# Order of ScalarE's work in the two convolution feed-forward stages: weight rounding ahead of the convolution taps

## What was changed

In the convolution stages, ScalarE rounds the next weights before it applies the taps, in both halves of a block: for p > 1 the taps of the gate half move behind `unit(h)` (they are now called in `gate`), and for every p the taps of the value half move behind `unit(h + 1)`. VectorE's order within a block stays as it is. Apart from that, those modulation sums whose last piece is accumulated at a value-half unit are done one unit earlier on TensorE (`sums`) and on VectorE (`taken`).

```diff
@@ background()
             elif (h - FIRST[1]) % 3:
 
-                sums.setdefault(h + 2, []).append((v, half))
-                taken.setdefault(h + 3, []).append((v, half))
+                sums.setdefault(h + 1, []).append((v, half))
+                taken.setdefault(h + 2, []).append((v, half))
             else:
@@ scalar_program, ffn
                 def gate(p, key):
                     if conv:
+                        if p > 1:
+                            taps(p, 0, key, tmp(0, p % 2))
                         q.wait_ge(*on("conv", n, p, 0))
                         ac.activation(view(key), tmp(0, p % 2), ACT.Gelu_apprx_tanh).then_inc(*up(s_ac, ("gate", n, p)))
@@
                         unit(h)
-                    elif conv:
-
-                        taps(p, 0, ("up", n, p, 0), tmp(0, p % 2))
-                        unit(h)
                     elif p == 1:
@@
                     gate(p, ("up", n, p, 0))
                     if n == 1 and 2 < p < 10:
                         load(*range(6 * p + 12, 6 * p + 16))
+                    unit(h + 1)
                     if conv:
                         taps(p, 1, ("up", n, p, 1), tmp(2, p % 2))
-                        unit(h + 1)
                     else:
-                        unit(h + 1)
                         half_out(p, 1, ("up", n, p, 1))
                     high(p, ("up", n, p, 1))
```

## What the kernel has to compute

```python
def causal_dwconv(x, w, b):
    k_width = w.shape[0]                       # 3 here
    s = x.shape[1]
    xp = jnp.pad(x, ((0, 0), (k_width - 1, 0), (0, 0)))
    y = b
    for k in range(k_width):
        y = y + xp[:, k:k + s] * w[k]
    return y

def conv_ffn(h, w_up, conv_w, conv_b, w_down):
    u = causal_dwconv(h @ w_up, conv_w, conv_b)
    g, val = jnp.split(u, 2, axis=-1)
    return (jax.nn.gelu(g) * val) @ w_down

# in each of the two layers:
mod = (c_act @ ada_w[i] + ada_b[i])[:, None, :]
sh_m, sc_m, gt_m, sh_f, sc_f, gt_f = jnp.split(mod, 6, axis=-1)
...
h = rmsnorm(x, norm_g[i, 2]) * (1.0 + sc_f) + sh_f
y = conv_ffn(h, ffn_w_up[i], ffn_conv_w[i], ffn_conv_b[i], ffn_w_down[i])
x = x + gt_f * rmsnorm(y, norm_g[i, 3])
```

## The kernel as it stood

| | before |
|---|---|
| median of 3 runs | 2747.3 us (2747.05 to 2749.5) |
| profiled execution: time, span | 2747.3 us, 2745.5 us |
| PE (TensorE matmul) busy | 2659.9 us, 97% |
| DVE (VectorE) busy | 1028.6 us, 37% |
| ACT (ScalarE) busy | 1387.4 us, 51% |
| POOL (GpSimd) busy | 1973.2 us, 72% |
| chain that ended last, by engine | PE 89%, DVE 7%, ACT 2%, DMA 1% |

### Profiler output for the unedited kernel

One profiled execution on the slowest core, in us unless ns is written; L12 is line 12 of the kernel. 1 busy time (PEld: TensorE's weight loads), 2 busy tenths in 40 slices (PEclk: granted clock), 3 DMA queues, 4 the chain that ended last, 5 costly groups with the idle time before them and its releaser, 6 DMA issues.

```text
span 2745.5 us, 35973 instructions
## 1 busy us (share of the span) xinstructions
PE 2659.9 (97%) x15016; PEld 2276.4 (83%) x15016; DVE 1028.6 (37%) x1695; ACT 1387.4 (51%) x1667; POOL 1973.2 (72%) x432
## 2 busy tenths in 40 slices
PE   7899988999999999999999999999999999999998
PEld 4789976799888778888888888888878888877887
DVE  6968867443212453121124311212441131245312
ACT  3754554555544455445455444544544454455543
POOL 3677764588787748878876688787648878774885
PEclk8999989999999999999999999999999999999999
DMA  8769842365555435546553455555425555543552
GB/s 325 281 231 360 322 161 108 139 223 185 201 186 182 177 115 198 185 169 215 193 185 144 153 199 186 198 188 180 154 106 205 195 192 192 184 170 122 188 196 108
DMA packets 80390, 521.78 MB, mean 190 GB/s; under 512 B 8908, under 2 KB 9292, under 8 KB 24420
## 3 DMA queue, kind: packets, MB, share of 16 engines
q1 hardware_dynamic: 73316, 494.30, 50.0%
q10 hardware_dynamic: 6912, 25.17, 2.3%
HBM read 518.38 MB, written 1.05 MB: 189 GB/s over the span
## 4 chain that ended last, share of the span: by engine, by line
PE 89%; DVE 7%; ACT 2%; DMA 1%; issue 0%; POOL 0%; SPq 0%; DVEq 0%; ACTq 0%
PE acc L555 17%; PE acc L594 16%; PE mb L532 11%; PE cb L532 11%; PE cb L507 10%; PE cb L534 6%; PE mb L534 6%; PE mb L647 2%; PE acc L859 1%; DVE hT L1859 1%; PE acc L507 1%; PE cb L820 1%; PE cb L647 1%; PE mb L844 1%; PE acc L482 1%; ACT whi L1171 1%
## 5 line engine op out<-in xcount | busy, mean ns | idle before, releaser
L2496 POOL TENSOR_TENSOR wlo<-raw,whi 128x2048 fp32r<-128x2048 f32 x428 | 1972.9, 4621 | 748.9 <-ACT whi L1171 675.3
L1171 ACT ACTIVATE whi<-raw 128x2048 fp32r<-128x2048 f32 x428 | 818.3, 1915 | 588.0 <-PE cb L532 250.0
L555 PE MATMUL acc<-whi,ARR 128*128 128x512 f32 x1312 | 367.9, 392 | 4.6 <-DVE ARR L1859 4.6
L532 PE MATMUL cb<-hT,whi 128*128 128x512 f32 x1280 | 335.4, 393 | 0.0
L532 PE MATMUL mb<-hT,whi 128*128 128x512 f32 x1280 | 334.1, 393 | 0.1
L555 PEld LDWEIGHTS acc<-whi,ARR 128*128 128x128 f32 x1312 | 246.5, 189 | 58.1 <-issue 7.7
L507 PE MATMUL cb<-hT,whi 128*128 128x256 f32 x1536 | 280.2, 284 | 0.0
L594 PE MATMUL acc<-whi,hT 128*128 128x512 f32 (+2 forms) x928 | 260.3, 389 | 7.1 <-DVE hT L1859 5.7
L532 PEld LDWEIGHTS mb<-hT,whi 128*128 128x128 f32 x1280 | 230.2, 189 | 43.8 <-issue 2.9
L532 PEld LDWEIGHTS cb<-hT,whi 128*128 128x128 f32 x1280 | 229.6, 189 | 40.5
L1928 DVE TENSOR_TENSOR cb<-cb,AR 128x512 f32<-128x512 f32 x80 | 56.0, 700 | 552.2 <-ACT AR L1179 552.1
(11 more groups left out here) (323 smaller groups left out, 3414.3 us busy)
## 6 DMA issues: line engine op xcount, KB each, us to landing
raw<-in_w SPq DMA_DIRECT2D x436, 1024.0 KB, 4.8
AR<-in_a SPq DMA_DIRECT2D x32, 512.0 KB, 5.6
AR<-in_a ACTq DMA_DIRECT2D x32, 512.0 KB, 6.2
z<-in_a ACTq DMA_DIRECT2D x16, 512.0 KB, 6.7
gb<-in_lng SPq DMA_DIRECT2D x12, 512.0 KB, 5.7
gb<-in_lnb SPq DMA_DIRECT2D x12, 512.0 KB, 6.6
gb<-in_normg SPq DMA_DIRECT2D x8, 512.0 KB, 7.1
x<-in_x SPq DMA_DIRECT2D x1, 1024.0 KB, 8.5
```

The source lines that it names most:

```text
L532: ins = pe.matmul(to[j], wh[:, w], hT[:, k, :], start=k == 0, stop=k == 7)
L555: ins = pe.matmul(acc[:, 2 * t + c, 0:c1 - c0], xs[y], a[:, kk * width + c0:kk * width + c1], start=first and kk == 0 and m == 0, stop=las ...
L1171: ac.activation(whi[i % NH][:, :], raw[u % NR][:, :], ACT.Copy).then_inc(*up(s_hi, ("hi", i)))
L2496: po.tensor_tensor(wlo[i % NH][:, :], raw[(i + NADA) % NR][:, :], whi[i % NH][:, :].bitcast(F32), ALU.subtract).then_inc(*up(s_lo, ("lo", i)))
```

## Measured

New time over old: 1.0086, so slower.

The kernel after takes 2772.2 us (median of 4 runs, 2771.38 to 2772.96), against 2748.4 us for the kernel before in the same comparison: a ratio of 1.0086 with a 95% interval of 1.0068 to 1.0103, some 24 us slower. The profiled execution took 2773.77 us, with a span of 2771.9 us, 26.4 over the span before.

The account below looks back on a forecast made before the run. The prediction took TensorE to bound both stages, so rounding first could only use up slack; waits of 2.3 us in `conv1`, 7.7 in `conv0` and 3.4 at the closes sum to 13.4, giving 2761 us, range 2752 to 2768.

Parts of the forecast that it names:

- That nothing could be gained: Block loops of both stages: TensorE is busy throughout, so earlier rounding shortens nothing; chance of faster 0.04.
- The plain delay, `conv1`: Blocks of `conv1`: 1.8 us of rounding plus 0.15 signal exceed 1.6 slack; six blocks wait about 0.4 us, 2.3 in all.
- Moving the sums only shifts their 0.86 us: Both moved modulation sums: their 0.86 us on TensorE falls into gaps that would have waited anyway, so no extra cost.
- Block 2 of `conv0` as any other, 0.4 us: Block 2 of `conv0`: waits about 0.4 us like a plain block, counted within the 7.7 us for `conv0`.
- The loads hold ScalarE's queue: `conv0`: four loads behind the later GELU end about 1.1 us after the value half; waits near 1.7, 0.9 or 0.2 us.
- The close: End of each stage: the last low part comes late, delaying the norm 1.7 us twice, 3.4 us in all.

## Afterwards

### Why the prediction was wrong in its size and right in its direction

**The main cause.** The kernel got slower because the value half's taps now wait behind a rounding of 1.92 us on ScalarE's single queue. Those taps start the only chain that TensorE needs soon, taps, product, freed bank; the rounded weights it needs four units later. With the value half's taps alone moved behind the rounding the kernel took 2764.3 us against 2748.5, 15.7 us of the 24. With the gate half's taps alone moved it took 2753.2 us, 4.9 over. With both moved and the modulation sums left where they were it took 2764.4 us, so the two halves overlap (TensorE's waits in `conv0` were 9.6 us with the value half alone, 3.1 with the gate half alone, 10.3 with both), and the sums add the rest (7.8 us). The forecast was 2761 us, between 2752 and 2768; 2772.2 was measured.

ScalarE worked its queue in order here: in the kernel after, taps whose input was complete at 315.1 us, when the value half ended, began at 318.25, after four loads to 316.33 and the rounding from 316.43. The Trainium skill states it in "TensorE: Matmul & The Clock Gate", Part 1, "Architectural detail", in the paragraph on engine queue depths: ACT and DVE are strict FIFO, and only TensorE's queue can pull weight loads ahead. The trace agrees, by the times just given.

**That nothing could be gained.** The forecast said that TensorE was busy for all of both block loops, so that earlier weights shorten nothing. This held: TensorE had no wait in either block loop before, and none of the kernels measured was faster than the kernel before.

**The plain delay, `conv1`.** The forecast had 0.4 us in each of six blocks and 1.7 at the close, 4.0 us in all. The stage got 4.9 us longer, from 182.8 to 187.7, with six waits listed at 0.27 or 0.28 us and one at 1.63. The mechanism and the count were right. A waiting block takes 17.49 us from the start of its gate half to that of the next where it took 16.98, so a listed idle of 0.28 us stands for 0.51: what is lost is counted from start to start, since the records of back-to-back matmuls overlap (one of 256 columns is listed with 0.28 us, and the next starts 0.12 us after it).

**Moving the sums only shifts their 0.86 us: this step failed, and it is the largest error.** The forecast let the moved sum fill time in which TensorE would have waited for the bank anyhow. But the sum itself waits, for VectorE to take the sum before it out of the bank that sums use, which is not the gate half's, and that step stands behind the product and the low part on VectorE. The two moved sums waited 2.58 and 2.76 us; the gate half's bank had come free 1.95 us before theirs both times, and the granted clock fell after them (0.57 over 4 us each time). With them put back the kernel took 2764.4 us, 7.8 us less, which lies inside the forecast's range. Moved alone, with ScalarE's old order, they cost nothing (2749.6 us, a ratio of 1.0002 with an interval of 0.9993 to 1.0012), so this cost belongs to the pair of edits and to neither alone.

**Block 2 of `conv0` as any other, 0.4 us: this failed too.** There the rounding ahead of the taps waited 1.56 us for its weights to land, and TensorE waited 2.92 us. In the kernel before ScalarE also waited for weights in this stage (2.8 us over two roundings), but behind the taps, and TensorE did not wait. With the old order in this one block the kernel took 2767.2 us, 5.0 less, though the waits listed in `conv0` fell only by 1.9 us; the rest fits the clock, which in that execution also stayed full behind one of the two sums, so that up to 1.7 us of the 5.0 may not belong to this block. This was to be read from the trace of before: what stands ahead of urgent work brings its own waits along.

**The loads hold ScalarE's queue.** The forecast put about 1.7 us on each of the last three blocks before the final one; they waited 1.20, 1.48 and 1.57 us. With the loads behind the value half's taps two of the three waits fell to 0.28 and 0.27 us, so the mechanism was right. The third rose to 2.80 us, as the pieces landed later and VectorE waited for them. `conv0` got 3.4 us shorter by this (200.5 to 197.0 us in the one profiled execution of each); the median of the whole kernel fell by 1.5 us, which the intervals do not separate from nothing. The loads are not the only link either: with the value half alone moved, the GELU already waited 1.58 us for VectorE, which was still busy with modulation pieces, and so the loads ran past the end of the value half even where the gate half's taps stayed in place. `conv0` can have this loop, late product, late pieces, late GELU, late loads, late taps: it alone has loads on ScalarE's queue, it has most of VectorE's modulation pieces, and VectorE is busy 124.0 of 142.1 us in its block loop and 56.2 of 145.0 in that of `conv1`. That the loop is what makes `conv0` dearer is read from the rows; no run isolates it. The same edit of the value half cost 4.9 us in `conv1`, so some 10.8 of its 15.7 us fell in `conv0`.

**The close.** The forecast had 1.7 us at each of the two stages' closes; the waits were 1.63 and 1.63.

**Where the number was helped by luck.** Without the moved sums the two stages' waits were 10.3 us in `conv0` against 9.4 in the forecast (7.7 and the close of 1.7), but not in the same places: block 2 waited 3.26 us instead of 0.4, and the three late blocks 0.76, 1.41 and 1.58 instead of 1.7 each. Errors of opposite sign met in that sum.

**The clock, not in the forecast at all.** Behind each of the three longest waits of `conv0` the granted clock was 0.57 of full speed (2.4 GHz) over 4 us, with 0.50, that is 1.2 GHz, inside; the two matmuls of a modulation sum took 1.76 and 2.07 us instead of 1.02. Each such stretch holds about 1.7 us less of full-speed work (an estimate: 0.43 of 4 us), 5.1 us in all. That the clock gives way when TensorE idles, and has only these two levels on a lone busy core, is in the Trainium skill, "TensorE: Matmul & The Clock Gate", Part 1; the trace agrees, with 1.00 in front of the waits and 0.50 behind them. Between the marks of `conv0` TensorE's busy time rose by 6.7 us (188.0 to 194.7), of which the clock is thus about 5.1; longer first matmuls behind each wait account for the rest as far as the rows show.

**What stays open.** With the sums moved `conv0` was 9.0 us longer than without, though the listed waits differ by only 4.5 us (14.8 against 10.3). The lower clock behind the two sums' waits is about 3.4 of the rest, and the opening of the stage ran longer at the lower clock in that execution (0.55 over the first 6.8 us, against 0.63 over 3.8), ahead of any moved sum. What decides whether the clock falls after a wait of this length is not known. Nor was it isolated why the gate half alone made the close of `conv0` wait 0.98 us.

### What to carry to other kernels

On an in-order engine, put first what the bottleneck engine will need first: here a result wanted within 5.5 us was placed behind one wanted four units later. When something is moved ahead of urgent work, count its duration and also every wait it may have itself (weights in flight, a bank that another engine must empty), and follow the delay once around the loop through every queue that is nearly full. A small edit that looks neutral is to be priced under the new order of the others: the moved sums cost nothing alone and 7.8 us in company.

### What the runs showed of the hardware

- A wait that the profile lists with 0.27 or 0.28 us made the distance between two block starts 0.51 us longer (17.49 against 16.98 us).
- The clock does not follow the length of a wait alone: in the kernel after it fell behind waits of 2.58, 2.76 and 2.92 us. But with the old order in block 2 a modulation sum waited 2.82 us, its two matmuls took 1.12 us, and the granted clock was 1.00 over the 12 us around it; and with the loads behind the taps it was 1.00 from 201 to 205 us, behind a wait of 2.71 us. So two waits of the same length can differ by some 1.7 us in what they cost (an estimate: 0.43 of 4 us).
- The opening of `conv0` ran at a granted clock of 0.50 over 6 us in the kernel before and at 1.00 over 7 us with only the value half's taps moved, so the lengths of a stage in single executions differ by up to about 3 us (an estimate) without any edit.
- Issuing four loads of 512 KB held ScalarE's queue for 1.8 to 2.3 us, in `conv0`, where the DMA engines were busy 0.4 to 1.0 of the time.
